# A layer's linear recurrence moved ahead of its cache-page stage, and the output projection moved into it

### What does this kernel compute?

```python
def trunk_layer(h, pos, s0, past, lam, lam_init, lb, attn_norm_w, w_in, ...):
    xn = rms_norm(h, attn_norm_w)
    q_h, k_h, i_h, log_f, g_h, q_d, k_d, v_d = project(xn, w_in, lb, pos)   # 7 blocks of 512 columns
    o_h, s_fin = hgrn2_recurrence(q_h, k_h, i_h, log_f, s0)   # S_t = diag(f_t) S_(t-1) + k_t i_t^T, o_t = S_t^T q_t
    if past is None:
        o_d = diff_attn_prompt(q_d, k_d, v_d, pos, lam)
    else:
        o_d = diff_attn_core(q_d, pos, [(k_past, v_past, kpos_past), (k_d, v_d, pos)], lam)
    oh = rms_norm(o_h, hgrn_norm_w) * sigmoid(g_h)
    od = rms_norm(o_d, diff_norm_w) * (1.0 - lam_init)
    h = h + concatenate([oh, od]) @ w_o
    return h + hier_moe(rms_norm(h, ffn_norm_w), ...)
```

### Which lines change?

The prompt's recurrence leaves the page stage. It runs in 48 new block slots between the projections: its levels beside the halves of the input's feature projection, its state and output steps beside quarters of the second and third token-major projection. The order of projections and the columns that each takes (`SPLITS`) change accordingly; the output gate's projection comes last, interleaved in halves with the prompt's attention. The recurrence's buffers move into slot 1 of the weight ring. The samples' recurrence stays in the page stage and works from copies of the sample columns (`save_sample`).

The output projection of the prompt's four row tiles runs in the page stage in 32 pieces of two matmuls (`PIECE_AT`), each tile followed by its norm, its turn and its logits. Its weights load into slots 4 and 5 before the third key unit. The last tile (the samples) is projected behind the page stage. The page stage has 112 slots instead of 146, the key units take the places 2, 3, 0, 2, 3, 1, ... instead of 1, 2, 3, 1, 2, 0, ..., and the first eight page turns come in steps 3 to 10 of the prompt's attention instead of in eight of its steps from 7 to 18.

```diff
-UNIT_SLOT = (1, 2, 3, 1, 2, 0, 3, 1, 2, 3, 1, 2, 3, 1, 2, 3)
-UNIT_AFTER = (None, None, None, 0, 0, None, 1, 1, 2, 3, 3, 4, 4, 5, 5, 6)
+UNIT_SLOT = (2, 3, 0, 2, 3, 1, 2, 3, 1, 2, 3, 1, 2, 3, 1, 2)
+UNIT_AFTER = (None, None, None, 0, 0, None, 1, 2, 2, 3, 3, 4, 4, 5, 5, 6)
...
-def hgrn_items():
-    items = [("turn", h, 0) for h in range(H)]
-    items += [("level", h, m) for m in range(len(LEVELS)) for h in range(H)]
+def hgrn_schedule():
+    at = {}
+    def put(s, *item):
+        at.setdefault(s, []).append(item)
+    for m in range(len(LEVELS)):
+        for h in range(H):
+            put(4 * m + h, "level", h, m)
+    for h in range(H):
+        put(17 + 2 * h, "turn", h, 0)
+        put(33 + h, "keys", h, 0)
+        put(35 + h, "state", h, 0)
+        put(41 + h, "out", 0, h)
+    return at
+def sample_items():
     gap = (None, 0, 0)
-    for h in range(H):
-        items += [("keys", h, 0), gap, ("state", h, 0)]
-    items += [gap, ("out", 0, 0), gap, ("out", 0, 1), gap, ("back", 0, 0), ("out", 0, 2), ("back", 0, 1), ("out", 0, 3), gap,
-              ("back", 0, 2), gap, ("back", 0, 3)]
-
-    items += [("s_turn", 0, 0), gap, ("s_out", 0, 0)] + [("s_batch", 0, b) for b in range(DB)] + [("s_norm", 0, 0), gap, gap, ("s_back", 0, 0)]
-    return items
+    return [("s_turn", 0, 0), gap, ("s_out", 0, 0), gap] + [x for b in range(DB) for x in (("s_batch", 0, b), gap)] + [("s_norm", 0, 0), gap, gap, ("s_back", 0, 0)]
...
         plan += [("in", l, j, (2, 3, 0, 1)[j % 4]) for j in range(7)]
-        plan += [("out", l, n, 1 - n) for n in range(2)]
-        free = {s: k - 8 for k, s in enumerate((2, 3, 4, 5, 0, 1, 6, 7))}
+        plan += [("out", l, n, 4 + n) for n in range(2)]
+        free = {s: k - 8 for k, s in enumerate((0, 3, 1, 2, 4, 5, 6, 7))}
...
-SPLITS = (4, 5, 6, 1, 2, 0, 3)
+SPLITS = (4, 1, 0, 2, 5, 6, 3)
...
-        AT = m_a[:, 0:2048].rearrange("p (h i t) -> p h i t", h=H, i=PT)
-        Sst = m_a[:, 2048:4096].rearrange("p (h i n) -> p h i n", h=H, i=PT)
+        AT = w_a[:, 4096:6144].rearrange("p (h i t) -> p h i t", h=H, i=PT)
+        Sst = w_a[:, 6144:8192].rearrange("p (h i n) -> p h i n", h=H, i=PT)
...
-        SLOTS = 146
-        FEAT_SLOTS = 15
-        SCORES = (0, 16, 24, 34, 45, 61, 79, 98)
-        TURN_AT = {t: 12 + x for x, t in enumerate((9, 10, 11, 12, 14, 15, 17, 18, 19, 20, 21, 22, 25, 26, 27, 28, 29, 30, 31, 32, 33, 34, 36, 37,
-                                                    39, 40, 41, 42, 46, 48, 50, 52, 55, 56, 57, 58, 62, 65, 67, 69, 73, 74, 75, 76,
-                                                    80, 83, 86, 88, 92, 93, 94, 95))}
+        SLOTS = 112
+        SCORES = (0, 7, 14, 22, 34, 46, 58, 70)
+        TURN_AT = {}
+        for n in range(1, DB):
+            free = [s for s in range(SCORES[n - 1] + 1, SCORES[n]) if n > 1 or s >= 4]
+            for k in range(8):
+                if n > 1 or k >= 4:
+                    TURN_AT.setdefault(free[k * len(free) // 8 if n > 1 else 0], []).append(8 * n + k)
         SUM_UP = (SCORES[3] + 1, SCORES[7] + 1)
-        VALUES = (45, 47, 49) + tuple(51 + 11 * k // 3 for k in range(13)) + tuple(107 + 2 * k for k in range(16))
-        NEW_AT = (26, SCORES[7])
+        VALUES = tuple(31 + 12 * k // 5 for k in range(16)) + tuple(79 + 9 * k // 5 for k in range(16))
+        NEW_AT = (4, SCORES[7])
         ROWS_AT = (VALUES[15] + 1, VALUES[31] + 1)
         V_HOME = tuple(v % 3 for v in range(16)) + (1, 2, 0, 3, 4, 5, 6, 1, 2, 0, 3, 4, 5, 6, 0, 5)
         NPAR = 13
         NQ = DB * NPG // 4
-        LATER = 3
-        ITEM_AT = {}
-        for k in range(len(items)):
-            ITEM_AT[FEAT_SLOTS + (4 * k if k < 5 else 20 + (k - 5) * 5 // 3 if k < 45 else 87 + (k - 45) * 6 // 5)] = items[k]
+        ITEM_AT = {76 + k: x for k, x in enumerate(items)}
+        PIECE_AT = {5 + 5 * k // 2: (k // 8, k // 4 % 2, k % 4) for k in range(32)}
+        PIECE_END = {(i, s): x for x, (i, s, c) in PIECE_AT.items() if c == 3}
...
+                        if (kind, q) == (0, 4):
+                            sp.wait_ge(hO, PT * (l + 1))
+                            sp.wait_ge(saved, l + 1)
+                            load_w(l * per + 7)
+                            load_w(l * per + 8)
                         if kind == 0:
                             w = q // 2
-                            if UNIT_AFTER[w] is None:
-                                sp.wait_ge(*last_use(("in", l, 6 if w == 5 else 3 + w)))
+                            if w == 5:
+                                sp.wait_ge(ho_t, PT * (l + 1))
+                                sp.wait_ge(s_stored, 16 * (l + 1))
+                            elif UNIT_AFTER[w] is None:
+                                sp.wait_ge(*last_use(("in", l, 4 + w)))
...
+            def out_piece(l, i, s, c0):
+                if c0 == 0:
+                    if i == 0:
+                        wwait(pe, ("out", l, s))
+                        pe.wait_ge(od_ok, PT * (l + 1))
+                    else:
+                        pe.wait_ge(wo_add, 10 * l + 2 * (i - 1) + s + 1)
+                    pe.wait_ge(o_ok, 6 * l + i + 1)
                 w = weights(("out", l, s), DC)
-                for c in range(DC):
-                    x = mm(bank[2 + s][:, :], oT[:, c, tok(i)], w[:, c, :], start=(c == 0), stop=(c == DC - 1))
-                x.then_inc(wo_ps, 1)
-
-            def out_parts(l):
+                for c in (2 * c0, 2 * c0 + 1):
+                    x = mm(bank[6 + s][:, :], oT[:, c, tok(i)], w[:, c, :], start=(c == 0), stop=(c == DC - 1))
+                if c0 == 3:
+                    x.then_inc(wo_ps, 1)
...
+            def block_slot(l, b):
+                t = (b - 16) // 4
+                if b < 16:
+                    proj_feat(l, LEVEL_GROUP + b // 2, (b % 2,))
+                else:
+                    if (b - 16) % 16 == 12:
+                        sample_parts(l, 1 + t // PT)
+                    proj_tok(l, 1 + t // PT, t % PT, ((b - 16) % 4,))
+                    if (b - 16) % 16 == 15:
+                        sample_sum(l, 1 + t // PT)
+                if b in (22, 26, 30, 34, 37):
+                    turn_qk(l, NT + (22, 26, 30, 34, 37).index(b))
+                for x in at_slot.get(b, []):
+                    hgrn(l, x)
...
+                sample_sum(l, 0)
+                for g in range(LEVEL_GROUP):
                     proj_feat(l, g)
-                    v = g - AT0
-                    if v == 0:
-                        pe.wait_ge(tp_ok, 12 * (l + 1))
-                        pe.wait_ge(qk_ok, 10 * (l + 1))
-                    if 0 <= v < 16:
+                    if g < 3:
+                        turn_qk(l, 2 + g)
+                for b in range(BSLOTS):
+                    block_slot(l, b)
+                pe.wait_ge(tp_ok, 12 * (l + 1))
+                pe.wait_ge(qk_ok, 10 * (l + 1))
+                pe.wait_ge(hN, PT * (l + 1))
+                for v in range(16 + 3):
+                    if v < 16:
+                        proj_feat(l, 8 * HG + v // 2, (v % 2,))
                         scores(l, v)
                     if 2 <= v < 18:
                         turn_a(l, v - 2)
                     if 3 <= v < 19:
                         values(l, v - 3)
-                    if v == 19:
-                        pe.wait_ge(pa_ate, 16 * (l + 1))
-                        pe.wait_ge(pa_od, 16 * (l + 1))
-                        pe.wait_ge(pa_exp, 16 * (l + 1))
-                    if v >= 19:
-                        page_slots(l, 3 * (v - 19), 3 * (v - 18))
+                pe.wait_ge(pa_od, 16 * (l + 1))
                 pe.wait_ge(fp_ok, 32 * (l + 1))
-                page_slots(l, FEAT_SLOTS, SLOTS)
+                for s in range(SLOTS):
+                    page_slot(l, s)
...
-                    if v in (7, 9, 11, 13, 15, 16, 17, 18):
-                        turn_pages(l, (7, 9, 11, 13, 15, 16, 17, 18).index(v))
+                    if 3 <= v < 11:
+                        turn_pages(l, v - 3)
```

More of the change, by code:

```diff
@@ L57 @@
 MAXX = 16
-AT0 = 8
+TOK_IN = (0, 4, 5)
+FEAT_IN = (1, 2, 3, 6)
+HF, HQ, HI, HG = range(4)
+LEVEL_GROUP = 8 * HI
+BSLOTS = 48
 XV = {"sel": 6, "ids": 7, "x": 9, "h": 17, "half": 17 + NT, "all": 17 + 2 * NT}
@@ L454, in build @@
         last_ps, yg_add = sem("last_tile_psum"), sem("gathered_rows_added")
-        xw, xd, xg, xv, xp, xa = ([sem(f"extra_{w}{l}") for l in range(L)]
-                                      for w in ("gate_up", "down", "gathered", "dve", "pe", "act"))
+        xw, xg, xv, xp, xa = ([sem(f"extra_{w}{l}") for l in range(L)]
+                                      for w in ("weights", "gathered", "dve", "pe", "act"))
         passed = sem("extra_waits_passed")
@@ L683, in _ @@
                     sp.wait_ge(sq_ps, DB * (l + 1))
[L684 to L688, removed]
-                    for q in range(3 * NE):
+                    homes = {0: (1, 2), 3: (3, 4), 1: (5, 6)}
+                    for q in range(3 * NE):
```

(129 more changed lines are left out.)

609 lines of the change are left out of this document (299 added, 310 removed).

### What did one profiled run look like?

One profiled execution on the slowest core, in us unless ns is written; L12 is line 12 of the kernel. 1 busy time (PEld: TensorE's weight loads), 2 busy tenths in 40 slices (PEclk: granted clock), 3 DMA queues, 4 the chain that ended last, 5 costly groups with the idle time before them and its releaser, 6 DMA issues. The chain is left out here.

```text
span 1710.2 us, 30668 instructions
## 1 busy us (share of the span) xinstructions
PE 1506.7 (88%) x12314; PEld 814.8 (48%) x12314; DVE 658.3 (38%) x1530; ACT 268.8 (16%) x586; POOL 133.0 (8%) x178
## 2 busy tenths in 40 slices
PE   6999997666989999999789999966767999999995
PEld 3448774344645543333244577734454454333331
DVE  2222666774523510000432147577745234000006
ACT  2012331101101001111020123311120110011012
POOL 0010000122100000000200000002211000000001
PEclk9999999778989899999899999987888988999998
DMA  8231128799883499999923211387999436999995
GB/s 243 85 139 56 50 75 274 248 327 344 302 325 113 181 361 411 411 411 411 390 75 117 83 50 50 130 298 258 356 325 342 200 126 246 391 411 411 411 412 211
DMA packets 170531, 430.08 MB, mean 251 GB/s; under 512 B 23890, under 2 KB 23891, under 8 KB 170387
## 3 DMA queue, kind: packets, MB, share of 16 engines
q1 hardware_dynamic: 156466, 379.33, 59.9%
q0 software_dynamic: 11040, 38.28, 6.1%
q10 hardware_dynamic: 2880, 10.49, 1.5%
HBM read 401.70 MB, written 26.35 MB: 250 GB/s over the span
## 5 line engine op out<-in xcount | busy, mean ns | idle before, releaser
L806 PE MATMUL bank<-xT,wslots 128*128 128x272 f32 x1024 | 242.4, 393 | 1.5 <-ACT heads L1418 0.8
L806 PEld LDWEIGHTS bank<-xT,wslots 128*128 128x128 f32 x1024 | 191.6, 190 | 42.1 <-issue 4.9
L1129 PE MATMUL bank<-wslots,heads 128*32 128x512 f32 (+2 forms) x608 | 196.4, 593 | 3.5 <-DVE heads L1965 3.5
L1129 PE MATMUL bank<-hgrn,heads 128*32 128x512 f32 (+2 forms) x832 | 184.3, 597 | 4.8 <-DMA hgrn<-in_w_up 4.8
L760 PE MATMUL bank<-wslots,xT 128*128 128x512 f32 x384 | 172.0, 601 | 5.8 <-DMA wslots<-in_w_in 4.1
L1768 DVE STREAM_TRANSPOSE wslots<-wslots 128x1024 f32<-128x1024 f32 x128 | 153.2, 1225 | 2.1 <-DMA wslots<-in_cache_k 1.2
L2090 DVE TENSOR_TENSOR temps<-temps,bank 128x512 f32<-128x512 f32 x22 | 15.1, 688 | 360.5 <-PE bank L1129 360.4
L1153 PE MATMUL bank<-wslots,temps 128*32 128x512 f32 (+2 forms) x608 | 145.0, 601 | 7.7 <-DMA xT<-in_w_down 7.7
L1059 PE MATMUL bank<-wslots,xT 128*128 128x512 f32 x256 | 114.3, 607 | 5.5 <-DMA wslots<-in_w_o 5.5
L760 PEld LDWEIGHTS bank<-wslots,xT 128*128 128x128 f32 x384 | 72.1, 193 | 93.3 <-issue 88.8
L864 PE MATMUL bank<-wslots,smalls 32*32 32x512 f32 x2048 | 90.4, 722 | 26.3 <-DVE wslots L1768 23.4
(11 more groups left out here) (330 smaller groups left out, 1737.6 us busy)
## 6 DMA issues: line engine op xcount, KB each, us to landing
wslots<-in_cache_k SPq DMA_DIRECT2D x256, 256.0 KB, 4.4
wslots<-in_cache_v SPq DMA_DIRECT2D x184, 256.0 KB, 4.8
wslots<-in_w_down SPq DMA_DIRECT2D x22, 2048.0 KB, 16.7
hgrn<-in_w_up SPq DMA_DIRECT2D x18, 2048.0 KB, 21.4
wslots<-in_w_gate SPq DMA_DIRECT2D x16, 2048.0 KB, 17.8
wslots<-in_w_in SPq DMA_DIRECT2D x14, 2048.0 KB, 10.9
heads<-in_cache_v SPq DMA_DIRECT2D x72, 256.0 KB, 4.4
hgrn<-in_w_gate SPq DMA_DIRECT2D x8, 2048.0 KB, 19.0
```

Of the source, the lines that this page charges most:

```text
L806: x = mm(bank[6 + g % 2][:, 0:HALF], w[:, c, h * P:(h + 1) * P], xT[:, c, half * HALF:(half + 1) * HALF], start=(c == 0), stop=(c == DC - 1))
L1129: x = mm(bank[2 + k][a:z, :], xeT[T_ % 2][:, c, a:z], expert_chunk((what, l, e), DC, c), start=(c == 0), stop=(c == DC - 1))
```

### How long did it take before?

| | |
|---|---|
| median of 3 runs | 1709.89 us (1707.01 to 1714.76) |
| the profiled execution, its own time | 1712.22 us |
| its span, on which all rows are | 1710.2 us |
| TensorE matmuls busy | 1506.7 us, 88% |
| VectorE / ScalarE / GpSimd busy | 658.3 / 268.8 / 133.0 us |
| moved by DMA | 430.08 MB, 251 GB/s over the span |
| mean granted TensorE clock | 0.933 |

### What did the forecast say?

Transfers were taken to set the page stage's floor. Per layer +40 us ahead, -50 in the page stage, -28 behind it make -38, over two layers -76; less some ten microseconds for stalls: 1645 us, range 1600 to 1690.

### Did it help?

Change in run time: +1.3%.

The changed kernel takes 1734.12 us, the median of 4 runs (1732.94 to 1739.62), against 1712.16 us for the kernel before on the same chip: a ratio of 1.0132, with a 95% interval of 1.0109 to 1.0155. It is slower by 1.3%. The profiled execution spans 1731.1 us.

A forecast was written before the change was run, and what follows sets the result against it.

The forecast's parts named there:

- The page stage was to fall from about 265 to about 215 us: Page stage, 235 to 500 us: the recurrence leaves, the output projection enters; about 265 to about 215 us, -50 per layer.
- a floor of bytes over bandwidth: Page stage: 67 MB of pages and 4 MB of output weights at 359 GB/s, 198 us, less 4 MB loaded early.
- The front was to grow by 40 us: Ahead of the pages: TensorE is already full, so the recurrence, an estimated 40 us per layer, adds about 40 us.
- the fear that its levels would stall TensorE: Recurrence levels ahead of the pages: VectorE and GpSimd steps alternate with TensorE; some ten microseconds taken off for stalls.
- The gap behind the pages: Between the pages and the first ranked expert: an estimated 83 us become about 55, -28 us per layer.
- The output projection was priced at its old 57.2 us: Page stage: the output projection adds its old TensorE time of 57.2 us, giving about 182 - 40 + 57 = 200 us.
- a rival: Chance 0.08 (slower by over 0.5%): late key loads, level stalls; front +65 us, page stage -45 us per layer; 1750 us.
- Its remark that buffers coming free would hold the page stage: Page stage, in the slower case: held by buffers coming free, it gives back only 45 us a layer.

### Why was the prediction wrong?

The forecast was 1645 us, faster by 4%; the kernel is slower by 1.3%. The main cause: the change moved work out of a stage that gave little back for it into one where every microsecond counts in full. With the recurrence and the output gate's projection gone and the output projection put behind the pages instead of among them, the page stage was only 12.7 us shorter than before in the first layer (206.7 in place of 219.4 us) and 7.9 us in the second, while the front grew by 61 us and the tail behind the pages by 5 to 8 us. Putting the output projection among the pages then gained 47 us a layer (the stage 24.5 us longer, the tail 71.8 us shorter). The two together lose about 10 us a layer: 9.3 us in the first and 11.6 in the second by the traces, 20.9 us in all.

Point by point:

- The page stage was to fall from about 265 to about 215 us, by the recurrence's time taken off and the output projection's added, with a floor of bytes over bandwidth. This is the step that failed. Measured between the first scores and the last values the stage went from 219 to 231 us, and from 215 to 231 us in the second layer. The forecast took no account of how the stage's idle time comes about. TensorE waits for pages and turned keys, and the loads wait for scores and values to free their buffers, 71 us of the stage in the changed kernel and 58 us in the kernel before. When all pieces of the output projection were taken out, for which TensorE had been busy 68.8 us, the stage became only 24.5 us shorter. Nor does a change of TensorE's work show by its busy time the other way: issuing the levels' matmuls of the recurrence twice in the kernel before made the stage 21.7 us longer, where they take 11.9 us. 15.4 us of that are longer pauses for instructions. In the kernel before such pauses took 10.4 us of the first layer's stage, and they were gone when the recurrence and the pieces were both out of it; that is most of the 12.7 us that came back.
- Bandwidth wasn't the whole limit either. With half the rows of every page loaded, the stage took 235.5 us at 161 GB/s, though each load then took 468 ns to issue in place of 332, so this doesn't show that the bytes were free. With half the columns, the issue time unchanged and the output projection behind the pages, the stage became 11 to 16 us shorter.
- The front was to grow by 40 us and grew by 61 and 62 us. The recurrence was cheaper than estimated, 27.6 us, and ran without stalls; the fear that its levels would stall TensorE was unfounded. Two terms were left out. The kernel before ran the output gate's projection partly behind the first page scores; the feature projections take 17.9 us more in the front for it. And the prompt's attention lost half of its filler: TensorE, busy for all of its 93.8 us before, now waits 11 us for the attention's probabilities, with VectorE busy 57.9 of 69.5 us.
- The gap behind the pages was to fall from 83 to 55 us; it fell from 114 to 50 us, by 64 us, and by 69 us in the second layer. The direction was right and the term too small, in part because the forecast counted 27 us of that gap as page stage. So the two are better taken together: they were to fall by 78 us a layer and fell by 52. Of the 47 us by which the sum for the first layer was off, 26 are these two and 21 are the front.
- The output projection was priced at its old 57.2 us. Among the pages TensorE was busy with it for 68.8 us, 673 ns a matmul in place of 607, at a granted clock of 0.86 in place of 1.00.
- The forecast named a rival: the front grows by 65 us, the page stage gives back only 45, and the kernel takes 1750 us. Its total came close to 1734 us, in part by luck. The front's 61 us came without the stalls of the levels that it named. The page stage by itself gave back nothing; only with the gap behind it are there 52 us. Key loads did begin after a later projection, but 116 us ahead of the first scores in place of 100, and 24 key pages had landed by then in both kernels. Its remark that buffers coming free would hold the page stage fits the 71 us of waits.

One rival of the main cause is untested. The change also gave the page stage a new schedule: other places and another order for the key units, and for one of them the loads wait for a later set of scores. No run kept the old schedule with the recurrence gone, so how much of the small return is due to the new schedule isn't shown. A sign of it is that VectorE, which turns the keys, waited for key pages 1.2 us in both layers together before, 35.2 us in the changed kernel and 84.3 us with the output projection behind the pages.

What sets the floor of the emptied page stage stays open too. With the output projection behind it and half the columns of every page it still took 191 to 196 us, at a transfer share of 0.62. The chain of work that ended last runs, with whole pages, through the issuing of page loads for 21% of the stage, landings of pages for 19%, and VectorE's turns for 10%; no run changed the issuing alone.

### What carries over to other kernels?

Before moving work out of a stage with idle time, measure how much shorter that stage becomes without it, and don't read it from busy times: here an estimated 43 us of matmuls left it (27.6 us for the recurrence as timed in its new place, 15.3 us for the gate's projection), and 8 to 13 us came back. Work taken from behind another stage and put into such a gap pays (here 47 us a layer for 57 us of matmuls), but not at the price of moving its own prerequisites into a stretch where TensorE is already full. And a projection that hides an attention's latency is itself a resource: halving it per step cost some 15 us a layer.

A test that halves the bytes of a transfer should leave its issue time alone. Halving the rows of each page made each load 136 ns slower to issue, and halving the columns did not.

### What did the runs show of the hardware?

TensorE can run out of instructions while pages are being loaded. The levels' matmuls issued twice had 18.3 us of idle time in front of them without any wait in the page stage of the kernel before, where transfers run at a share of 0.79, and 0.8 us in the front of the changed kernel, where their share is 0.10. With them issued twice, all 13 pauses of TensorE in the first layer's page stage that are 0.6 us or longer and that nothing released, 25.8 us together, end 1.2 to 1.6 us after a 16 KB block of the instruction queue has landed, and so do all 4 in the kernel before, 10.4 us together. The Trainium skill (Runtime: NRT & Kernel Launch, Instruction fetch mechanics) states that the sequencer fetches instructions through a DMA queue of its own and that crossing a block is mostly hidden. The queue of its own is in the traces, and in the front, with the levels' matmuls issued twice, 15 blocks landed with a single pause of 0.8 us. In the page stage the crossing wasn't hidden. That the page transfers delay the blocks there is the likely reason, and no run isolates it.

The granted clock was 0.71 in the emptied page stage (TensorE busy 124.7 of 206.7 us), 0.86 with the output projection in it (184.0 of 231.2 us), and 1.00 in the levels' stretch of the front, where TensorE is busy throughout. The busy share alone doesn't order such stretches: the tail of the changed kernel, busy 38.8 of 50.3 us, had 0.67. The page scores' matmuls took 749 ns in the emptied stage and 668 ns with the output projection in it, which agrees with the pieces paying a part of their cost back.

Loading 64 rows of a page in place of 128 made the issue slower, 468 ns in place of 332, while the landing came sooner, 2.7 us in place of 4.6; 128 rows of half the columns kept the 332 ns and landed after 2.2 us.
